# Mixer of a conditioned decoder layer: one eviction placed between two head norms, one projection placed ahead of the output transposes

## The edit

Nothing is added or removed. On TensorE, fill 6 of a chunk is issued ahead of the two `heads_transposed` groups, no longer behind them (in chunk 0, which has no such groups, nothing moves). On ScalarE, the eviction of fill 4 goes between head norms 2 and 3, no longer behind both.

```diff
@@ tensor, mixer
                 project(*next(fill), bank="high")
                 if c < 3:
                     scores(c + 1, "high")
+                project(*next(fill), bank="high")
                 if c:
                     heads_transposed(c - 1, 0, "high")
                     heads_transposed(c - 1, 1, "high")
-                project(*next(fill), bank="high")
                 project(*next(fill), bank="high")
@@ scalar, mixer
                 head_norm(c, 1)
                 fill(c, 3)
                 head_norm(c, 2)
+                fill(c, 4)
                 head_norm(c, 3)
-                for i in range(4, 8):
+                for i in range(5, 8):
                     fill(c, i)
```

## The program it belongs to

```
x = x + g1 * 0.5 * SwiGLU_1(mod(rms(x)))
h = mod(rms(x))
[q|k|v|g|u|a_r|a_p] = h @ W_in
y_r = (swish(g) * GroupNorm(Retention_chunkwise(rope(q), rope(k), v))) @ W_r
y_p = CausalMultiScalePool(u) @ W_p
x = x + g2 * ((sigmoid(a_r) * y_r + sigmoid(a_p) * y_p) @ W_out)
x = x + g3 * 0.5 * SwiGLU_2(mod(rms(x)))
out = rms(x)

retention, per chunk of 128 tokens and head (4 heads, keys 256, values 512):
  scores = (q @ k.T) * inner_decay
  out    = scores @ v + (q * q_decay) @ state
  state  = chunk_decay * state + (k * k_decay).T @ v
```

## The kernel as it stood

| | |
|---|---|
| time, median of 2 runs | 3603.33 us (3603.18 to 3603.49) |
| the profiled execution | 3603.86 us |
| its span, slowest core (core 3) | 3602.5 us |
| spans of the 8 cores | 3593.4 to 3602.5 us |
| granted TensorE clock, mean per core | 0.997 to 0.998 |
| TensorE busy with matmuls | 97% of the span |
| VectorE, ScalarE, GpSimd busy | 47%, 29%, 18% |
| mean load of the 16 DMA engines, hardware and software queue | 50.0%, 11.9% |

### Its profile

The page is one execution under the profiler, slowest core; times in us unless marked ns, Lnnn a source line. Parts: engine busy times, 40 slices in busy tenths (PEclk is TensorE's granted clock), DMA queues, the critical chain, the costliest instruction groups (busy, mean ns, idle before and its releaser), DMA issues.

```text
span 3602.5 us, 49365 instructions; the slowest of 8 cores (3593.4 to 3602.5 us)
## 1 busy us (share of the span) xinstructions
PE 3496.0 (97%) x16813; PEld 1604.3 (45%) x16813; DVE 1684.6 (47%) x2499; ACT 1047.0 (29%) x1597; POOL 637.3 (18%) x529
## 2 busy tenths in 40 slices
PE   3999999999999999999999999999999999999998
PEld 1444444444444444444444444444444444444443
DVE  5332463563246564655456465555533333333332
ACT  2221221312134051423415052331503223322331
POOL 1011020120132212323222222323101001110110
PEclk9999999999999999999999999999999999999999
DMA  9998979985463736556463735545354565565643
GB/s 223 195 176 210 194 200 222 176 254 176 160 215 120 230 109 203 168 160 206 127 220 112 224 127 163 195 133 205 110 197 156 181 202 172 190 199 186 204 160 127
DMA packets 135489, 646.93 MB, mean 180 GB/s; under 512 B 11985, under 2 KB 22353, under 8 KB 84049
## 3 DMA queue, kind: packets, MB, share of 16 engines
q1 hardware_dynamic: 104482, 587.68, 50.0%
q0 software_dynamic: 30768, 56.10, 11.9%
HBM read 643.22 MB, written 112.20 MB: 210 GB/s over the span
## 4 chain that ended last, share of the span: by engine, by line
PE 89%; DMA 4%; DVE 2%; issue 2%; ACT 1%; another core or an unknown queue 1%; SPq 0%; DVEq 0%; ACTq 0%
PE ps L440 30%; PE ps L515 20%; PE ps L449 16%; PE ps L587 6%; PE ps L631 6%; DMA arena<-ada_w 4%; PE ps L644 3%; PE ps L655 3%; PE ps L554 1%; PE ps L565 1%; PE ps L574 1%; PE ps L549 1%; DMA arena<-s 1%; ACT arena L992 1%
## 5 line engine op out<-in xcount | busy, mean ns | idle before, releaser
L440 PE MATMUL ps<-arena 128*128 128x512 bf16 x5632 | 1230.3, 381 | 48.3 <-ACT arena L859 37.9
L440 PEld LDWEIGHTS ps<-arena 128*128 128x128 bf16 x5632 | 552.2, 98 | 722.7 <-issue 65.0
L515 PE MATMUL ps<-arena 128*128 128x512 bf16 x3584 | 807.9, 379 | 10.6 <-ACT arena L962 7.0
L449 PE MATMUL ps<-arena 128*128 128x512 bf16 x2816 | 612.0, 379 | 0.0
L1119 DVE TENSOR_TENSOR arena<-arena,ps 128x512 bf16<-128x512 f32 x352 | 240.3, 685 | 694.7 <-PE ps L440 630.2
L515 PEld LDWEIGHTS ps<-arena 128*128 128x128 bf16 x3584 | 346.0, 98 | 423.4 <-issue 20.8
L1383 POOL TENSOR_TENSOR arena<-arena 128x512 f32<-128x512 f32 x176 | 241.7, 1394 | 1361.3 <-DVE arena L1048 1138.2
L871 ACT ACTIVATE arena<-ps 128x512 f32<-128x512 f32 x352 | 210.0, 597 | 832.5 <-PE ps L440 789.2
L449 PEld LDWEIGHTS ps<-arena 128*128 128x128 bf16 x2816 | 275.5, 98 | 332.3
L836 ACT ACTIVATE arena<-arena 128x512 f32<-128x512 f32 (+1 forms) x256 | 156.4, 624 | 862.0 <-DMA arena<-x_between 449.7
L1125 DVE SCALAR_TENSOR_TENSOR arena<-ps,arena 128x512 f32<-128x512 f32 x128 | 95.1, 743 | 328.1 <-PE ps L449 328.1
(11 more groups left out here) (84 smaller groups left out, 2327.1 us busy)
## 6 DMA issues: line engine op xcount, KB each, us to landing
arena<-s_in SPq DMA_DIRECT2D x144, 1024.0 KB, 5.2
arena<-s SPq DMA_DIRECT2D x132, 1024.0 KB, 6.0
arena<-s SPq DMA_DIRECT2D x96, 704.0 KB, 4.7
arena<-ada_w SPq DMA_DIRECT2D x72, 512.0 KB, 14.1
x_between<-arena SPq DMA_DIRECT2D x32, 1024.0 KB, 10.0
arena<-x_between SPq DMA_DIRECT2D x32, 1024.0 KB, 10.4
arena<-s_r SPq DMA_DIRECT2D x32, 1024.0 KB, 7.5
s<-ffn_w POOLq DMA_DIRECT2D x22, 1024.0 KB, 22.0
```

Of the source, the lines that this page charges most:

```text
L440: i = e.matmul(psf(f), lhsT=w[:, dc, c0:c0 + 128], rhs=hT[t % 2][:, dc, :], start=dc == 0, stop=dc == 7)
L449: i = e.matmul(psf(f), lhsT=w[:, s, :], rhs=hidden(s), start=s == 0, stop=s == NS - 1)
L515: m = e.matmul(psf(f), lhsT=held[name][:, dc, i % 4 * 128:(i % 4 + 1) * 128], rhs=h[:, dc, :], start=dc == 0, stop=dc == 7)
```

## A guess before measuring

TensorE, busy 97% of the span, bounds the kernel, so only its pauses can be gained: 7.8 + 6.8 + 1.2 = 15.8 us off 3603.3 gives 3587.5 us. The range is 3584.0 to 3595.5, the likeliest case 3585 to 3591.

## Measured

About level: a run takes 0.4% less time than it did.

The changed kernel takes 3588.03 us (median of 11 runs) against 3603.11 for the kernel before (10 runs). The ratio is 0.996 with a 95% interval of 0.9949 to 0.997, so 11 to 18 us less. The forecast was 3587.5. The medians include some executions (three of the 10, one of the 11) in which one die or both ran slower at a lower granted clock; the ratios and all that follows leave such executions out, and the two experiments without a ratio have a single undisturbed one each.

The account below looks back on a forecast made before the run.

Parts of the forecast that it names:

- Term 1: Chunks 0 and 1, 16 waits: fill 4's earlier eviction lets fill 5 start sooner after the `kt` transposes, 7.8 us.
- The floor of 0.12: Pause in us that stays before fill 5 in each of 16 places, as chunk 2 shows with an undelayed eviction.
- Term 2: Second output transpose group: fill 6 issued first covers six waits for VectorE's reading of the `kt` bank, 6.8 us.
- term 3: First `ap` after chunk 3, two tiles: its bank is released by the first `gated` instruction, not the second, 1.2 us.
- The margin of 0.17: Chunk 2: the first output transposes come 0.17 us after the `kt` bank's release, so they do not wait.
- The slack of 0.4 us: VectorE before chunk 3's head statistics: 0.4 us of its 1.54 us idle time is left as the first head comes earlier.
- the estimate of 3627 us: Time if the new alternation cost a table switch of about 2.66 us ahead of fill 4, fill 5 2.0 us later.
- rival D: Chunks 0 and 1: an extra table load before fill 4 delays fill 5 by 0.6 us; time 3604.9, chance 0.02.
- A: Only Term 1 comes; at the output transposes the pause moves one place on; gain 7.8 + 1.2, time 3594.3, chance 0.08.
- B: Only Term 2 comes; fill 4's eviction is no earlier in effect; gain 6.8 + 1.2, time 3595.3, chance 0.06.
- E: The change does nothing: TensorE waits elsewhere, as at a ring load, for what the mixer gains; 3603.3, chance 0.02.
- C: The pause left before fill 5 and two leftovers vanish too, about 3.1 us more; time 3584.4, chance 0.05.

Follow-up runs that it names:

- the two experiments without a ratio: `kt` bank read behind the scores in chunk 2, from the changed kernel: mixers 1615.1 us; head norm 3 computed twice, from the kernel before: mixers 1636.6 us.
- the first run: Only fill 4's eviction moved between head norms 2 and 3 on ScalarE, from the kernel before: mixers 1621.8 us, ratio 0.9984.

## Review

### Why the prediction was right, and where it was not

**The sum.** 15.8 us were forecast and 15.6 measured in the mixers, 16.1 in the span, 11 to 18 in the times. The forecast of 3587.5 lies 0.5 from the median. The likeliest case came.

**Term 1**, 7.8 us. Measured as the difference between the change and the TensorE edit alone: 1618.9 - 1611.4 = 7.5. The floor of 0.12 that the undisturbed chunk 2 had shown is what stayed (0.57 from `kt` to fill 5, 0.55 to 0.56 forecast), and moving the eviction further forward gains nothing, as it should if only the matmuls' end is waited for. The forecast "shrinks to nothing" was not met to the letter: one wait of 0.24 us stays, and this is most of the 0.3 that the term lacks. What the term's text missed is its condition. It stands there as if it held by itself; alone it gives 5.3. The prediction looked for what comes late next behind the delayed head norm, but not at what TensorE meets earlier when the pause is gone: the `kt` bank in chunk 1, whose reader had 0.3 us to spare and now lacked 0.2. The sum has no term for this lock. That it cost nothing in the changed kernel was luck: the TensorE edit, reasoned out for chunk 2, covers it in chunk 1 as well. The expectation of the first run repeated this step and was off by a third.

**Term 2**, 6.8, **and term 3**, 1.2. The TensorE edit alone gave 8.2 for the 8.0 of both. The `gated` waits fell by 0.59 in each of the two tiles, 1.2 in all, so term 2 measured 7.0. The margin of 0.17 was 0.16. It is what decides: with the bank's reader moved back by one instruction the wait was back with 0.62 us. The slack of 0.4 us forecast for the head statistics was 0.42. In tile 4, where about 0.2 was to stay, chunk 2 keeps 0.08 over its like (7.15 against 7.07 us from `kt` to the first head output).

**The alternation of functions on ScalarE.** No table load came in: the slowest core has 24 loads at L962, 32 at L999 and 24 at L975 in both kernels. The Trainium skill says on the page "ScalarE: Activation LUTs", section "Table sets: the hidden batching unit", that cheap functions, identity among them, are in every set, and the trace agrees. The price of a switch is another matter. The prediction quotes about 2.66 us with the drain from the Trainium skill, the same page, section "What ACT_TABLE_LOAD costs". This trace shows half of that (kernel before, tile 2, chunk 0):

```profile
1496.74 0.21 ACT L999 ACTIVATE arena<-arena 128x4 f32<-128x4 f32 x1
1496.97 1.28 ACT L962 ACT_TABLE_LOAD   x1
1498.27 0.60 ACT L962 ACTIVATE arena<-ps 128x512 bf16<-128x512 f32 x1
```

From the end of the square root at 1496.95 to the start of the Silu it is 1.32 us, and no idle time of the length of the load stands on either side. So the estimate of 3627 us was too dear, and rival D, priced from the row of 1.28 us, is the one to go by.

**The rivals.** A (the pause moves one place on) and B (the eviction is no earlier in effect) are excluded by the two edits alone; D (a table load) by the rows; E (the gain is lost elsewhere) by the span, which fell by as much as the mixers. C, that the floor goes as well, did not come.

### What to carry to other kernels

Where one engine sets the end, compute each of its pauses from start to start, find the one instruction that is late, and count what stands ahead of it in its engine's queue: 0.66 us more of queue was 0.67 us more of pause here, and 0.66 less of queue was 0.49 less of pause, since the eviction then started as soon as its matmuls ended. A pause behind a slow reader goes when as much independent work as it lacks is issued ahead of the waiting group; with buffers that go round in order this also changes who waits for whom, so the new owner of each bank has to be listed with its release time, and margins of a tenth of a microsecond count. Removing one pause brings the engine earlier to the next lock, so two such edits are worth measuring alone and together: here they gave 5.3 and 8.2 alone and 15.6 as a pair.

### What the runs showed of the hardware

The idle figure of TensorE's rows leaves out pauses of up to 0.17 us. The new wait of the ScalarE edit, 0.21 us in most tiles, has no row of its own in the list of waits and shows only as 16 transposes that take 1.27 instead of 1.06 us; on the slowest core only the longest of the eight, in tile 4, is listed, at 0.2 and with no releaser. A table load on ScalarE takes 1.28 us in all 137 cases of each kernel, and the next instruction starts 0.01 us behind it. And one of the 16 evictions of fill 4 in chunks 0 and 1 starts about 0.3 us late, on all eight cores and at the same place of one program (0.24 us of pause in tile 6 of the changed kernel, 0.25 in tile 2 of the run with fill 4 ahead of both norms); no run here shows the cause.
